# Filler products on TensorE in each head of the prompt's forgetting attention

### Which function is being tuned?

```python
s = jnp.einsum('bqhd,bkhd->bhqk', qi, k, preferred_element_type=jnp.float32) * scale
mask = k_pos[None, :] <= pi[:, None]
s = s + (li - lk_t)                   # cumulative sums of log forget
s = jnp.where(mask[None, None], s, -jnp.inf)
p = jax.nn.softmax(s, axis=-1)
return jnp.einsum('bhqk,bkhd->bqhd', p.astype(v.dtype), v)
```

### What was edited?

Inside the loop, and in the forgetting attention alone, `preparation` begins step 1 with 8 products and step 3 with 7, each of the identity with 256 mask columns in bf16, written to the first 256 columns of `rough`. In step 1 they stand ahead of the transposes of the second half of queries and keys, in step 3 ahead of the first rough maximum. Six heads (1 to 6) have them.

```diff
@@ -1227,6 +1227,7 @@
 SPIN_FIRST, SPIN_STEP = 30, 8
+SPIN_AT = {1: 8, 3: 7}
 DOUBLES = 4
@@ -1435,6 +1436,9 @@
                 def preparation(n, b, step):
+                    if stacked and step in SPIN_AT and not isinstance(n, int):
+                        for m in range(SPIN_AT[step]):
+                            pe.matmul(rough[:, 0:2 * P], ident_bf[:, :], spin_cols, start=True, stop=True)
                     for r in PREP_AT.get(step, ()):
```

### What did one profiled run look like?

One profiled execution on the slowest core, in us unless ns is written; L12 is line 12 of the kernel. 1 busy time (PEld: TensorE's weight loads), 2 busy tenths in 40 slices (PEclk: granted clock), 3 DMA queues, 4 the chain that ended last, 5 costly groups with the idle time before them and its releaser, 6 DMA issues. The chain is left out here.

```text
span 2733.6 us, 42156 instructions
## 1 busy us (share of the span) xinstructions
PE 2518.9 (92%) x15703; PEld 2240.1 (82%) x15703; DVE 1392.8 (51%) x2069; ACT 897.4 (33%) x1683; POOL 962.6 (35%) x665
## 2 busy tenths in 40 slices
PE   4899999999996998889989799998699999999997
PEld 3899999978885888778855577777699999998885
DVE  6655555555765221555433453344855555545555
ACT  6322222234442010534323153333422222223442
POOL 4544444356671000011000121132744444435764
PEclk7999999999998999899989996799799999999998
DMA  4122222165662220100043300033122222236653
GB/s 127 53 77 76 76 77 73 59 233 185 208 219 73 77 87 18 43 28 0 10 167 138 138 1 0 0 114 103 40 73 72 72 72 72 72 120 203 223 200 125
DMA packets 190642, 260.02 MB, mean 95 GB/s; under 512 B 26192, under 2 KB 138448, under 8 KB 188496
## 3 DMA queue, kind: packets, MB, share of 16 engines
q1 hardware_dynamic: 190544, 258.72, 29.1%
HBM read 210.13 MB, written 48.55 MB: 95 GB/s over the span
## 5 line engine op out<-in xcount | busy, mean ns | idle before, releaser
L62 PE MATMUL ffn_bank<-x_hi,ffn_w_w_hi 128*128 128x256 f32 (+1 forms) x2464 | 737.3, 299 | 43.6 <-DVE x_lo L692 17.4
L63 PE MATMUL ffn_bank<-x_lo,ffn_w_w_hi 128*128 128x256 f32 (+1 forms) x2464 | 735.1, 298 | 0.0
L64 PE MATMUL ffn_bank<-x_hi,ffn_w_w_lo 128*128 128x256 f32 (+1 forms) x2464 | 734.8, 298 | 0.0
L62 PEld LDWEIGHTS ffn_bank<-x_hi,ffn_w_w_hi 128*128 128x128 f32 x2464 | 473.2, 192 | 46.6 <-issue 19.1
L63 PEld LDWEIGHTS ffn_bank<-x_lo,ffn_w_w_hi 128*128 128x128 f32 x2464 | 473.7, 192 | 0.0
L64 PEld LDWEIGHTS ffn_bank<-x_hi,ffn_w_w_lo 128*128 128x128 f32 x2464 | 473.5, 192 | 0.0
L490 POOL TENSOR_TENSOR ffn_e_dn_lo<-ffn_e_dn_raw,ffn_e_dn_hi 128x1024 fp32r<-128x1024 f32 x132 | 323.2, 2457 | 192.8 <-ACT ffn_e_dn_hi L550 192.8
L723 DVE TENSOR_TENSOR ffn_e_a_lo<-ffn_e_a_raw,ffn_e_a_hi 128x384 fp32r<-128x384 f32 x132 | 278.9, 2118 | 200.7 <-ACT ffn_e_a_hi L552 200.7
L463 POOL TENSOR_TENSOR ffn_w_w_lo<-gu_raw,ffn_w_w_hi 128x512 fp32r<-128x512 f32 x176 | 233.5, 1327 | 252.2 <-ACT ffn_w_w_hi L507 252.2
L62 PE MATMUL ffn_bank<-ffn_e_dn_hi,ffn_e_a_hi 128*128 128x512 f32 x792 | 309.9, 391 | 6.3 <-DVE ffn_e_a_lo L723 6.2
L63 PE MATMUL ffn_bank<-ffn_e_dn_lo,ffn_e_a_hi 128*128 128x512 f32 x792 | 308.9, 390 | 0.0
(11 more groups left out here) (378 smaller groups left out, 3935.7 us busy)
## 6 DMA issues: line engine op xcount, KB each, us to landing
ffn_e_dn_raw<-in_w_ffn_down SPq DMA_DIRECT2D x132, 512.0 KB, 3.7
gu_raw<-in_w_ffn_gu SPq DMA_DIRECT2D x88, 512.0 KB, 5.2
ffn_e_a_raw<-a_rows SPq DMA_DIRECT2D x132, 192.0 KB, 3.8
a_rows<-ffn_w_a_st SPq DMA_DIRECT2D x44, 512.0 KB, 2.9
h<-all_acc SPq DMA_DIRECT2D x18, 512.0 KB, 2.9
dec_high_fk<-in_cache_fox_k SPq DMA_DIRECT2D x8, 1024.0 KB, 5.4
dec_x_fv<-in_cache_fox_v SPq DMA_DIRECT2D x8, 1024.0 KB, 4.8
out_fox<-inp_stage SPq DMA_DIRECT2D x27, 256.0 KB, 2.0
```

The lines of the kernel that those rows point to most:

```text
L62: pe.matmul(out, w_hi, x_hi, start=first, stop=False)
L63: pe.matmul(out, w_hi, x_lo, start=False, stop=False)
L64: return pe.matmul(out, w_lo, x_hi, start=False, stop=last)
```

### How long did it take before?

| what | value |
|---|---|
| device time, median of three | 2725.54 us |
| the profiled execution's own time | 2735.37 us |
| its span | 2733.6 us |
| mean granted TensorE clock | 0.946 |
| TensorE busy | 2518.9 us, 92% |
| VectorE, ScalarE, GpSimd busy | 1392.8, 897.4, 962.6 us |

### Faster or slower?

The kernel now needs 1.2% less time.

| | before | after |
|---|---|---|
| device time, median of four | 2725.76 us (2723.52 to 2731.25) | 2699.41 us (2697.27 to 2701.51) |
| ratio of the times, 95% interval | | 0.988 (0.9838 to 0.9921) |
| the profiled execution's own time | 2735.37 us | 2701.51 us |
| its span | 2733.6 us | 2699.7 us |
| mean granted TensorE clock | 0.946 | 0.960 |

What follows compares the result with a forecast made beforehand. TensorE was taken to bound the forgetting attention over the prompt. Up to 34.6 us back, reduced for the unfilled last head and for timed runs losing perhaps some 25 us, gave 2699 us, 8 times in 10 between 2686 and 2722.

Steps and rivals of the forecast that it cites:

- TensorE bounds the stage and that its clock, not its work, is what is lost: Forgetting attention over the prompt: TensorE nearly full; three heads took 98.96 us, against 64.4 us at the full clock.
- the filler costs nothing at the full clock: In each head, 0.9 and 0.8 us of filler fit idles of 1.14 and 0.91 us, leaving 0.2 and 0.1 us.
- both idles have to be closed: In each head, filler before the idles of 1.14 and 0.91 us, behind which the clock falls; up to 34.6 us back.
- a head without idles keeps the clock, and one with them loses it: Forgetting attention: clock falls behind the two idles; without idles it holds, as the other attention shows, 20.00 busy at 1.00.
- the timed executions lose some 25 us, as they lie 10 us under the profiled one: Whole kernel: timed runs lie 10 us under the profiled one, so may have lost some 25 us rather than 34.6.
- the last head, without filler, can still cost a fall: Last head of the forgetting attention: it gets no filler, so its idles can still drop the clock; no size given.

### Why was the prediction right, and which step of it was wrong?

**The main cause.** In the kernel before, TensorE's clock falls to 0.50 in the forgetting attention, behind the idle of 0.9 us ahead of the first rough maximum (within 1 us in the first two of three falls, 2.4 us in the third), and three heads take 98.96 us instead of 64.4 us. The 7 filler products of step 3 fill that idle. With them alone the kernel took 2700.99 us, the change's whole gain; with the 8 of step 1 alone it took 2724.67 us, against 2727.02 us for the kernel before in the same session. In the changed kernel the granted clock stays at 1.00 until after the last head, and the stage is 34.5 us shorter in the profile (194.53 for 228.99 us).

**That TensorE bounds the stage and that its clock, not its work, is what is lost** was right. In windows of 20 us TensorE is busy for 18 to 20 us both before and after, at a granted clock of 0.50 to 0.76 before and 1.00 after.

**That the filler costs nothing at the full clock** was right. A head took 21.46 us before and 21.47 us after, since the products stand where TensorE waited for VectorE anyway; the idle of 1.14 us fell to 0.26 to 0.28 us, where 0.2 us was forecast, and ahead of the first rough maximum, where 0.1 us was forecast, none is left. Put at a step without idle, the same 15 products made a head 23.04 us long and the kernel 2708.01 us.

**That both idles have to be closed** was wrong. The prediction named the pair of 1.14 and 0.91 us as what drops the clock, and gave filler to both a part in the gain. The larger one is harmless here: with it open and the smaller one filled, four of four executions took 2698.70 to 2702.21 us. The smaller one is not: with it open and the larger one filled, nine of ten took 2721 to 2739 us. Size alone does not tell which idle matters; the timeline had shown that the fall comes behind the second, and the prediction did not use it.

**That a head without idles keeps the clock, and one with them loses it** holds only in its first half. In the kernel before, three heads of the profile ran through both idles at the full clock and the next three fell. With 16 more warm-up products and no filler, the profiled execution ran through both idles of every head at 1.00, and seven of ten took 2699 to 2706 us; with 32 more, the profile had one fall, and the ten took 2710 to 2721 us. As it stood, the kernel took over 2714 us in all but one of 19 executions in one session (2700.59 us) and in all 13 of another. So in these traces no head fell with the smaller idle filled, and something beside the idle decides whether it falls where the idle is open. The position of the heads in time is the likeliest: 16 more products moved them by 0.6 us and 32 more by 2.8 us, and the longer warm-up of the two did worse. But both did better than the kernel before, and no run shows what the position is counted against. The Trainium skill, "TensorE: Matmul & The Clock Gate", section "Part 1: The HAM clock gate (the "warmup" mystery)", says that the gate's count does not begin anew with a kernel, so that the same kernel can change clock at other points from run to run. The spread of the kernel before, 2700.59 to 2748.28 us with one and the same program, agrees; why the kernel before nonetheless lay above 2714 us in 31 of 32 executions stays open. Its section "A second HAM failure mode: psum-queue depth-cycling" tells of a clock that swings between its two levels because TensorE micro-idles between groups of products; the fall behind an idle of 0.91 us in this trace agrees with that, though here VectorE's result is waited for.

**That the timed executions lose some 25 us, as they lie 10 us under the profiled one**, was right in size: 2725.76 - 2699.41 = 26.4 us. The size was taken from one difference of times and not from a trace, and 25 us off the 2725.54 us before is 2700.5 us and not the 2699 us that was forecast, so that the forecast came out within 1 us is in part luck. The profiled execution, at 2735.37 us, had three slow heads, each 11.0 to 12.5 us over 21.46 us. How many the others had was not seen; two such heads, an estimate from these three, are 22 to 25 us, near what the median lost.

**That the last head, without filler, can still cost a fall** was allowed for and did not show. In the profile of the changed kernel its idles of 1.15 and 0.77 us stand open and the clock stays at 1.00, and in the twelve executions of the three kernels whose step 3 has the filler, none took over 2710.22 us.

**What stays open.** The same 15 products at a step without idle left both idles open, and yet the granted clock stayed at 1.00 in the profile and four executions took 2706.26 to 2712.40 us. They lengthen each head by 1.6 us and so move every later idle. With 8 products more in each head, at an unchanged length of the head, the clock did fall, which speaks against the products and for the position; but 8 are fewer than 15, and no run kept the length of a head and added products to its full part. Nor was it tried whether filler in step 3 holds at every start: it was measured at two. Why the idle of 1.14 us is harmless was not tried either.

### What carries over to other kernels?

When a stage's products grow slower in the trace while its busy share stays near full, read the granted clock in fine windows and look at what stands right ahead of each fall: an idle of under 1 us can be it. Filler that reads what is there and writes what nobody reads cost nothing where the engine waited anyway (21.47 for 21.46 us a head), and one filler ahead of the wait that precedes the fall may do all the work, so try them one by one. Without any filler, 16 more products ahead of the stage, which moved its heads by 0.6 us, took the median from 2727.02 to 2704.03 us, so in such a kernel a gain of 1% needs the clock read in both traces before it is believed.

### What did the runs show of the hardware that was not expected?

- An idle of 0.90 to 0.91 us was followed within 1 us by the first fall of the granted clock from 1.00 to 0.50 in three kernels (before, filler of step 1 alone, 32 more warm-up products), and one of 1.14 us, 3.4 us earlier in the same head, was not. In the first of these, three earlier heads had the same idle of 0.89 to 0.91 us and no fall.
- Once fallen, the clock stayed at 0.50 although TensorE was busy all the time: in the kernel before, 26.00 of 26.00 us from 1646 to 1672 us; the head behind a fall took 32.4 to 34.0 us instead of 21.5.
- One program, without any change, spread from 2700.59 to 2748.28 us in one session; with the filler of step 3, in three kernels, twelve executions stayed within 2697.27 to 2710.22 us.
